# Experts' outputs added to rows in memory by an adding indirect transfer, in place of a store, a zero fill and a last combining stage

## The diff under test

- The rows after the mixers are also stored to a buffer in memory, `sums_d`, while merge runs. `ys_d`, its zero fill at the start of the kernel and the combining stage are gone.
- The route stage gives, for each place of each block, the token or a mark for an empty place, and the gate of that place. Empty places are left out of the gather (beyond the bounds) and go to 128 dummy rows of `sums_d` in the add.
- The gate is multiplied into the hidden rows in the rounds. The y of each round is added to its tokens' rows by an indirect transfer with an add, issued by GpSimd, which also waits for its landing.
- The first gather and the first load of down weights are issued in the route stage.
- A last stage copies `sums_d` to the outputs, memory to memory.

```diff
 def merge_and_route(nc, k, io):
                 def store(i):
+                    sp.wait_ge(s_h, i + 1)
+                    sp.dma_start(dram_rows(k.sums, i), k.h[0:rows_of(i), ORDER[i], :]).then_inc(s_start, 16)
                     sp.wait_ge(s_xn, i + 1)
                     sp.dma_start(dram_rows(k.xn, i), xn[0:rows_of(i), i % 2, :]).then_inc(s_st[i % 2], 16)
...
+            @block.gpsimd
+            def _(pool):
+                pool.memset(k.x, 0.0).then_inc(q_zero, 1)
+                pool.wait_ge(q_zero, 1)
+                pool.wait_ge(q_order, 1)
+                pool.tensor_copy(k.x_row[:], k.order[:, 0, 0:1]).then_inc(q_row, 1)
+                pool.wait_ge(q_row, 1)
+                pool.indirect_dma_start(out=k.x, out_offset=None, in_=k.xn,
+                                        in_offset=bass.IndirectOffsetOnAxis(ap=k.x_row[:], axis=0),
+                                        bounds_check=TOKENS - 1, oob_is_err=False).then_inc(k.s_x, 16)
...
 def experts(nc, k, io):
-        def times_up(dve):
-            return dve.tensor_tensor(hid[:], hid[:], k.ps[:, 3, :], ALU.mult)
+        def times_up(dve, e):
+            gate = k.gate[:, e:e + 1] if isinstance(e, int) else k.gate[:, bass.ds(e, 1)]
+            return dve.scalar_tensor_tensor(out=hid[:], in0=hid[:], scalar=gate, in1=k.ps[:, 3, :], op0=ALU.mult, op1=ALU.mult)
...
+        def gather_rows(pool, index, landed):
+            pool.indirect_dma_start(out=x[:], out_offset=None, in_=k.xn, in_offset=bass.IndirectOffsetOnAxis(ap=index, axis=0),
+                                    bounds_check=TOKENS - 1, oob_is_err=False).then_inc(landed, 16)
+
+        def add_rows(pool, index, landed):
+            pool.indirect_dma_start(out=k.sums, out_offset=bass.IndirectOffsetOnAxis(ap=index, axis=0), in_=y[:], in_offset=None,
+                                    bounds_check=TOKENS + BLOCK - 1, compute_op=ALU.add).then_inc(landed, 16)
...
-                def store(p):
-                    sp.wait_ge(s_yk, p + 2)
-                    sp.sem_inc(s_go, 1)
-                    sp.dma_start(one(ys, p), y[:]).then_inc(s_ys, 16)
...
-                with pool.Fori(0, E) as e:
+                pool.sem_inc(s_free, 1)
+                pool.wait_ge(s_xt, 2)
+                pool.tensor_copy(row[:], k.order[:, 1, 0:1]).then_inc(s_row, 1)
+                pool.wait_ge(s_row, 1)
+                gather_rows(pool, row[:], s_x)
+                with pool.Fori(2, E) as e:
                     pool.wait_ge(s_xt, e + 1)
-                    pool.tensor_copy(row[:], k.order[:, bass.ds(e, 1)]).then_inc(s_row, 1)
-                    pool.wait_ge(s_row, e + 1)
+                    pool.tensor_copy(row[:], k.order[:, bass.ds(e, 1), 0]).then_inc(s_row, 1)
+                    pool.wait_ge(s_row, e)
                     pool.sem_inc(s_gp, 1)
-                    pool.indirect_dma_start(out=x[:], out_offset=None, in_=k.xn,
-                                            in_offset=bass.IndirectOffsetOnAxis(ap=row[:], axis=0)).then_inc(s_x, 16)
+                    gather_rows(pool, row[:], s_x)
+                    pool.tensor_copy(y_row[:], k.order[:, bass.ds(e - 2, 1), 1]).then_inc(s_y_row, 1)
+                    pool.wait_ge(s_y_row, e - 1)
+                    pool.wait_ge(s_yk, e)
+                    pool.sem_inc(s_gp, 1)
+                    add_rows(pool, y_row[:], s_sum)
+                    pool.wait_ge(s_sum, 16 * (e - 1))
+                    pool.sem_inc(s_free, 1)
+                for p in (E - 2, E - 1):
+                    pool.tensor_copy(y_row[:], k.order[:, p, 1:2]).then_inc(s_y_row, 1)
+                    pool.wait_ge(s_y_row, p + 1)
+                    pool.wait_ge(s_yk, p + 2)
+                    add_rows(pool, y_row[:], s_sum)
+                    pool.wait_ge(s_sum, 16 * (p + 1))
+                    pool.sem_inc(s_free, 1)
...
                 def output(e):
                     act.wait_ge(s_use2, e * HB + HB)
-                    act.wait_ge(s_ys, e * 16)
+                    act.wait_ge(s_free, e)
                     keep_y(act).then_inc(s_yk, 1)
...
-def combine(nc, k, io):
...
+def copy_out(nc, k, io):
+    done = k.sem("o_out")
+    with nc.Block() as block:
+        @block.sync
+        def _(sp):
+            for n in range(2):
+                half = slice(SEQ // 2 * n, SEQ // 2 * (n + 1))
+                sp.dma_start(k.y_rows[half], k.sums[NS + SEQ // 2 * n:NS + SEQ // 2 * (n + 1)]).then_inc(done, 16)
+            sp.dma_start(io["y_sample"].rearrange("b t d -> (b t) d"), k.sums[0:NS]).then_inc(done, 16)
+            sp.wait_ge(done, 48)
```

More of the change, by code:

```diff
@@ L38 @@
 SPARE = 16
+BEYOND = 4096
 EARLY = 2
@@ L99, in constant_table @@
     ids = np.stack([NS + P * (i - 1) + t if i else t for i in ORDER], 1)
-    put("token", ids)
+    put("token1", ids + 1)
+    put("dummy", TOKENS + t[:, None] + 1)
     put("places", row * np.arange(BLOCK)[None])
@@ L480, in project @@
         meta_kT = sb("meta_kT", [P, HEADS, META])
-        zeros = k.cat[:, KD, W:D]
         def staging(p):
@@ L522, in project @@
         s_rest, s_gqk, s_ach = sem("p_rest"), sem("p_gqk"), sem("p_ach")
-        s_zero, s_spare, s_back = sem("p_zero"), sem("p_spare"), sem("p_back")
+        s_back = sem("p_back")
         s_tab, s_con, s_rows, s_qp, s_sp, s_qd, s_nq = (sem("p_tab"), sem("p_con"), sem("p_rows"), sem("p_qp"), sem("p_sp"),
@@ L612, in _ @@
             def _(pool):
[L613 to L617, removed]
                 pool.wait_ge(s_rows, 2)
@@ L623, in _ @@
                     r.gather(pool, n)
-                pool.wait_ge(s_spare, 16)
             @block.tensor
@@ L1774, in places @@
             for j in range(2):
-                dve.tensor_scalar(self.hot[:, j, i, :], routing(k, "places"), self.shift[:, j, i:i + 1], routing(k, "token")[:, i:i + 1],
-                                  ALU.is_equal, ALU.mult)
+                dve.tensor_scalar(self.hot[:, j, i, :], routing(k, "places"), self.shift[:, j, i:i + 1], None, ALU.is_equal)
 def merge_and_route(nc, k, io):
@@ L1824, in merge_and_route @@
         s_ch, s_st = sem("m_ch"), [sem("m_st0"), sem("m_st1")]
+        s_start = sem("m_start")
         x_rows = io["x_prompt"][0].rearrange("(i p) d -> i p d", p=P)
@@ L1872, in _ @@
                 sp.wait_ge(s_first, 32)
+                sp.wait_ge(s_start, 16 * TILES)
                 sp.wait_ge(s_st[0], 16 * 5)
@@ L2137, in merge_and_route @@
         merging.close()
+        k.x, k.y, k.w2 = k.cat[:, 0, :], k.cat[:, 2, :], k.cat[:, 3:7, :]
+        k.x_row = k.held.enter_context(nc.sbuf_tensor("x_row", [P, 1], U32, side="right"))
+        k.s_x, k.s_w2 = nc.alloc_semaphore("e_x_"), nc.alloc_semaphore("e_w2_")
         k.first_h13 = k.held.enter_context(nc.sbuf_tensor("first_h13", [P, 2, KD, DE], F32R, side="right"))
@@ L2143, in merge_and_route @@
         lead = sb("r_lead", [P, 2, T])
-        slot_f = sb("r_slot_f", [P, 2, T])
         spare_f, spare_e = sb("r_spare_f", [1, SPARE, E]), sb("r_spare_e", [1, SPARE])
-        whose = sb("r_whose", [P, 2, T, E + SPARE], F32R)
-        gsum = sb("r_gsum", [P, 2, T])
+        B = E + SPARE
+        whose, token_of = sb("r_whose", [P, 2, T, B], F32R), sb("r_token_of", [P, 2, T, B], F32R)
+        gate_of = sb("r_gate_of", [P, 2, T, 2, B], F32R)
+        beyond = sb("r_beyond", [P, 2, B])
+        gsum, gates = sb("r_gsum", [P, 2, T]), sb("r_gates", [P, 2, T])
+        gate_h, gate_l = sb("r_gate_h", [P, 2, T], F32R), sb("r_gate_l", [P, 2, T], F32R)
         q_cnt, q_extra, q_start, q_whose, q_ot = sem("q_cnt"), sem("q_extra"), sem("q_start"), sem("q_whose"), sem("q_ot")
-        COUNT, START, SUM = 1, 2, 3
+        q_zero, q_order, q_row, q_gate, q_gs = sem("q_zero"), sem("q_order"), sem("q_row"), sem("q_gate"), sem("q_gs")
+        COUNT, START, SUM, GATE = 1, 2, 3, 5
         with nc.Block() as block:
@@ L2175, in _ @@
                     choosing.tt(block_of[:, j], block_of[:, j], e_of[:, j], ALU.add)
[L2176 to L2180, removed]
+                    choosing.tt(whose[:, j], routing(k, "blocks").unsqueeze(1).to_broadcast([P, T, B]),
+                                block_of[:, j].unsqueeze(2).to_broadcast([P, T, B]), ALU.is_equal)
+                    dve.tensor_tensor(token_of[:, j], whose[:, j].bitcast(F32), routing(k, "token1").unsqueeze(2).to_broadcast([P, T, B]),
+                                      ALU.mult).then_inc(q_whose, 1)
                 chain.link(dve.tensor_copy(starts[0:1], k.ps[0:1, START, 0:2 * E]))
@@ L2188, in _ @@
                 dve.wait_ge(q_ot, 1)
-                dve.tensor_copy(k.order[:], k.ps[:, SUM, 0:E + SPARE])
+                found = k.ps[:, SUM, 0:B]
+                dve.tensor_scalar(beyond[:, 0], found, 0.5, float(BEYOND), ALU.is_lt, ALU.mult)
+                chain.link(dve.tensor_scalar(beyond[:, 1], found, 0.5, routing(k, "dummy"), ALU.is_lt, ALU.mult))
+                dve.scalar_tensor_tensor(out=k.order[:, :, 0], in0=found, scalar=-1.0, in1=beyond[:, 0], op0=ALU.add,
```

(109 more changed lines are left out.)

1 line of the change is left out of this document (removed).

## The computation

```python
def grouped_experts(xf, eidx, gates, w1, w3, w2):
    ...
    xb = x_pad[slot_tok].reshape(n_blk, MOE_BLOCK, d)

    def run(args):
        xblk, ei = args
        h = jax.nn.silu(xblk @ w1[ei]) * (xblk @ w3[ei])
        return h @ w2[ei]

    yb = lax.map(run, (xb, blk_expert)).reshape(cap, d)
    contrib = yb[dest] * gate_s[:, None].astype(yb.dtype)
    return jnp.zeros((n, d), yb.dtype).at[tok_s].add(contrib)

# in reference(), with hp the rows after the mixers:
    hp = hp + hier_moe(rms_norm(hp, norm2[l]), ...)
```

## Baseline

| what | value |
| --- | --- |
| median time of three runs | 1906.9 us |
| the profiled execution's own span | 1898.6 us |
| TensorE busy over the span | 1635.4 us, 86% |
| GpSimd copies of an index column, 32 of them | mean 2530 ns, from 0.18 to 3.72 us |
| 1305 to 1850 us (expert rounds) | PE busy 541.13 of 545 us, granted clock 0.99, DMA share 0.96, 387 GB/s |
| 1850 to 1899 us (the end) | DMA share 0.75, 276 GB/s |
| last copy of y begins / first gather of combine / end | 1850.14 / 1856.74 / 1898.6 us |
| start to start of the down product's matmuls, 1841.9 to 1847.2 us | 0.43 us, before 1837 us and after 1848 us 0.23 us |

### One profiled run, no edit

The page is one execution under the profiler, slowest core; times in us unless marked ns, Lnnn a source line. Parts: engine busy times, 40 slices in busy tenths (PEclk is TensorE's granted clock), DMA queues, the critical chain, the costliest instruction groups (busy, mean ns, idle before and its releaser), DMA issues. The chain is left out here.

```text
span 1898.6 us, 37282 instructions
## 1 busy us (share of the span) xinstructions
PE 1635.4 (86%) x15058; PEld 1277.9 (67%) x15058; DVE 1292.4 (68%) x1743; ACT 855.2 (45%) x1358; POOL 383.0 (20%) x353
## 2 busy tenths in 40 slices
PE   6879899999478889688889699659999999999990
PEld 3647676788357777456656488448888888888870
DVE  6447342044668787679885555678898898898854
ACT  5341302132122323243434554337878787787750
POOL 0002122200213333223333000001121112221203
PEclk8989999999568999899999899869999999999995
DMA  9539599713878999999999624069999999999947
GB/s 339 186 112 359 220 347 375 292 50 127 303 263 336 383 352 419 384 344 365 379 369 382 247 89 157 28 240 358 400 410 410 403 410 405 410 409 406 407 183 285
DMA packets 108656, 585.89 MB, mean 309 GB/s; under 512 B 14673, under 2 KB 20081, under 8 KB 55537
## 3 DMA queue, kind: packets, MB, share of 16 engines
q0 software_dynamic: 46608, 304.43, 42.0%
q1 hardware_dynamic: 61920, 279.59, 37.5%
HBM read 538.00 MB, written 45.97 MB: 308 GB/s over the span
## 5 line engine op out<-in xcount | busy, mean ns | idle before, releaser
L2309 DVE TENSOR_TENSOR e_l<-first_w,first_h 128x1024 fp32r<-128x1024 f32 x256 | 294.7, 1218 | 9.7 <-ACT first_h L2306 7.4
L2306 ACT CAST first_h<-first_w 128x1024 fp32r<-128x1024 f32 x248 | 242.9, 1053 | 43.0 <-DMA first_w<-in_w_gate 28.2
L2268 PE MATMUL ps<-first_h,e_xh 128*128 128x512 f32 x512 | 205.4, 401 | 3.6 <-DVE e_xl L2318 3.6
L2269 PE MATMUL ps<-e_l,e_xh 128*128 128x512 f32 x512 | 203.0, 396 | 0.0
L2270 PE MATMUL ps<-first_h,e_xl 128*128 128x512 f32 x512 | 200.9, 392 | 0.0
L644 PE MATMUL ps<-wh,xh 128*128 128x512 f32 (+1 forms) x432 | 183.8, 426 | 6.2 <-DVE wl L879 6.2
L2387 POOL COPY e_row<-order 128x1 uint32 x32 | 81.0, 2530 | 513.8 <-PE ps L2276 417.3
L645 PE MATMUL ps<-wl,xh 128*128 128x512 f32 (+1 forms) x432 | 174.8, 405 | 0.0
L646 PE MATMUL ps<-wh,xl 128*128 128x512 f32 (+1 forms) x432 | 174.6, 404 | 0.0
L2315 DVE TENSOR_TENSOR e_l<-e_w,e_h 128x1024 fp32r<-128x1024 f32 x128 | 148.2, 1220 | 8.1 <-ACT e_h L2312 8.1
L387 DVE STREAM_TRANSPOSE first_w<-first_w 128x2048 f32<-128x2048 f32 x53 | 121.4, 2298 | 6.5 <-DMA first_w<-in_cache_k,rows 6.3
(11 more groups left out here) (363 smaller groups left out, 3203.6 us busy)
## 6 DMA issues: line engine op xcount, KB each, us to landing
e_w<-in_w_down SPq DMA_DIRECT2D x32, 2048.0 KB, 9.0
first_w<-in_w_up SPq DMA_DIRECT2D x62, 1024.0 KB, 7.9
first_w<-in_w_gate SPq DMA_DIRECT2D x62, 1024.0 KB, 10.9
cat<-in_w_in SPq DMA_DIRECT2D x8, 2048.0 KB, 13.0
ys_d<-e_y SPq DMA_DIRECT2D x32, 512.0 KB, 10.1
ys_d<-cat POOLq DMA_DIRECT2D x1, 8192.0 KB, 32.6
kT<-in_x_prompt SPq DMA_DIRECT2D x8, 512.0 KB, 8.2
first_w<-in_w_out SPq DMA_DIRECT2D x4, 1024.0 KB, 10.5
```

What stands on the lines that cost most here:

```text
L2268: pe.matmul(out, high, w_high, start=first, stop=False)
L2269: pe.matmul(out, high, w_low, start=False, stop=False)
L2306: return act.copy(h13[:, :, kk, :], w13[:, :, kk, :])
L2309: return dve.tensor_tensor(l13[:, :, kk, :], w13[:, :, kk, :], h13[:, :, kk, :].bitcast(F32), ALU.subtract)
```

## A guess before measuring

A ring of waits bounds each round: 30.3 us, some 2.8 for the clock, 3 off, taken as 30; 12 over 18.0 in 29 rounds gives +350 us, the end -15. Forecast 2245 us, between 2090 and 2440; slower 0.90.

## On the chip

Run time went up by 12.5%.

The changed kernel takes 2144.36 us (median of 6 runs, 2130.86 to 2182.46), the kernel before 1905.78 us: a ratio of 1.1248, 95% interval [1.1194, 1.1302], about 239 us slower. The run of 2182.46 us counts as a slow one, over 1.5% above the fastest, and is left out of the ratio. The profiled execution of after has a span of 2150.7 us, that of before 1898.6 us.

What follows compares the result with a forecast made beforehand.

Steps and rivals of the forecast that it cites:

- The ring: Expert rounds: turn, down product, copy of y, add landed, gather landed, next turn, passed one after another once a round.
- The size of the ring: Length of one expert round in the changed kernel: 30 us, an estimate, against 18.0 before, in 29 rounds: +350 us.
- the price of the add: Landing time of GpSimd's adding transfer of y in each round, taken as 10.1 us.
- The stand-in: A plain store of y in the kernel before, landing in 10.1 us, used in place of the add's landing.
- The clock term: Slower matmuls after TensorE idles in a round: some 2.8 us more in the ring.
- the prediction's row: Profile row of the kernel before, giving the down product in a round as 5.8 us.
- TensorE's clock: TensorE idles near 10 us each round; after 3.42 us idle a matmul took 0.76 us instead of 0.39.
- The end and the start: After the last y: about 33 us instead of 48, so -15; route and zero fill: a few us, both directions.
- The strongest way to the other side: Add and gather together land within some 6 us, ring fits 18 us: near 1890 us; faster 0.07, same 0.03.

## Looking back

### Why the kernel became slower, and where the prediction was right and wrong

**The main cause.** GpSimd issues both the gather of rows and the add of y, and in the changed order it waits until the add of expert e-2 has landed before it may issue the gather of e+1. TensorE turns the rows of an expert before it does the down product that gives the next y. So each round has to pass add, gather, transposes, down product and copy of y one after another: 27.46 us on average instead of 18.16, over 29 rounds 269.7 us. Shifting the add and its wait by one loop step, with every transfer kept, gave a round of 18.95 us and 1909.1 us instead of 2144.4: 235 of the 239 us. Putting one such wait into the kernel before, with its plain store and no add, gave 2142.5 us. The wait at this place makes the loss by itself, and moving it away removes nearly all of the loss.

**The ring, and its links: right in kind.** The prediction named this ring (turn, down product, copy of y, add landed, gather landed) and its order before the run, and forecast a slower kernel. The trace has each link end to end: in the round from 1719.75 to 1747.50 us the add took 6.34 us, the way to the gather's issue 1.98, the gather 8.27, the transposes 1.67, the down product 7.52, the copy of y 1.01 and the way to the next add 0.96, together 27.75. The Trainium skill has this reading in "Perfetto Trace Analysis", section Roofline: if matmul and memory utilization are both low, the kernel is bound by latency. The trace agrees in so far as both fell together: in the rounds TensorE's busy share went from 99% to 76% and the DMA share from 0.96 to 0.74.

**The size of the ring: too long.** The term that was mis-sized is the price of the add. It was taken as 10.1 us, the landing of the plain store in the kernel before, and 3 us were then taken off the whole ring for skipped rows and freer DMA engines. The add landed in 6.2 us (median), the gather in 7.8 instead of 9.2: 5.3 us less in all, not 3. The stand-in was wrong in two ways that partly cancel, which is luck. Most of its 10.1 us was time beside weight loads on full DMA engines: in the kernel before, the first 29 stores landed in 7.4 to 11.3 us, and the last three, with nothing else moving (202 GB/s over 2.6 us is their own 512 KB), in 2.6. With the gather of the kernel before held behind its store, the same store took 2.6 to 2.7 us and 8.0 to 10.0 in turn, with the DMA engines half busy or full during the two that were looked at. And the add costs more than a store: in the changed kernel it takes 6.2 us even where hardly anything else moves. The windows view of one of its landings (stretch, its length, busy time of PE, PEld, DVE, ACT and POOL, granted clock, DMA share, GB/s; 86 GB/s over 6.3 us is its own 512 KB):

```profile
1719.80:1726.10 6.30, 6.30 (x29) 5.07 (x28) 6.04 (x7) 6.30 (x8) 1.55 (x1) 1.00 0.57 86
```

The clock term was too large as well: in the round above the down product took 7.5 us where the prediction's row has 5.8, so 1.7 us more, and 2.8 us more were forecast for the ring. The other way went a start that the prediction left out: the first round took 43.43 us, and the other 28 took 26.89 on average. The sum of 30 us a round and +350 us became 27.5 and +270, the time 2144 instead of 2245 us, in the lower part of the stated 2090 to 2440.

**TensorE's clock: right in kind.** After idling 6.98 us before the transposes, the first matmul of the down product took 0.78 us where it takes 0.39 at the upper of the two levels (2.4 GHz), and the granted clock of the rounds fell from 0.99 to 0.88. This is a consequence that lengthens the ring, not a cause of its own.

**The end and the start: right.** From the last copy of y to the end it was 48.5 us and is 31.1, 17.4 less where 15 were forecast. For the stages ahead of the rounds a few us in both directions were forecast, and up to the gather of expert 2 it is 3.3 us more.

**The strongest way to the other side** was a ring that fits into the old round, near 1890 us, and it asked for add and gather to land within some 6 us together. They took 14.0 (6.2 and 7.8), so it did not come about. Even with the ring open, by the add one step later, the kernel was not faster: 1909.1 us against 1904.7. A plain write in place of the add, which leaves out the sum, then gave 1890.6 us. With the DMA engines full in both, they moved 376 GB/s with the add and 386 with the plain write, so the adding takes DMA time from the weights, a term that the prediction did not have inside a round.

**Is the wait needed at all?** The Trainium skill, "DMA: Bandwidth & Descriptors", section Rules for kernel authors, says that an accumulating transfer reads its destination and writes it later, so that a write landing in between is lost, and tells one to wait for the earlier transfer. All kernels here with an add wait for its landing before the next add, so no run shows such a loss. What the runs show is that the place of the wait decides its price: ahead of the next gather it cost 235 us more than with add and wait one step later, where GpSimd waits ahead of the next gather for the turned rows and no longer for the landing.

**What stays open.** With the landing awaited behind the next gather (2011.4 us, one run) long rounds and rounds of 18.2 us took turns, and why was not settled. The rounds with the add one step later take 18.95 us against 18.16 before. A plain write at that place brings 0.53 of that back. The remaining 0.26 us a round, 7.5 us in all, of which 4.5 lie in the first of the 29 rounds (22.37 us against 17.87), were not taken apart.

### What to carry to other kernels

When a queue gets a second transfer with a wait for its landing, follow what stands behind that wait in the same queue: if the data for the next round's first step is issued there, and that step comes before the one which releases the wait, the round cannot be shorter than the sum of these landings and the steps between them (here 27.75 us), even where every engine has idle time. Move the wait to where its event is already due (here one loop step), before pricing the transfers themselves. Do not carry a landing read from a stretch with full DMA engines into one where they will be idle: here the same store took some 10 us in the one and 2.6 in the other. And price an add by a row of an add.

### What the runs showed of the hardware that was not expected

- The same 512 KB store landed in 10.1 us (median of 32) in the kernel before, with the DMA engines 96% busy in the rounds, and in 2.6 us where nothing else moved (the last three). With the gather held behind it, landings of 2.6 to 2.7 and 8.0 to 10.0 us took turns in one run.
- An indirect transfer with an add has a price of its own: with hardly anything else moving it landed in 6.3 us and the plain write of the same rows in 3.4 (DMA share 0.57 and 0.39); its issue on GpSimd took 1.61 us against 1.05, the next step began 7.01 us after the issue against 4.08, and off the critical ring it still cost about 0.5 us a round (376 against 386 GB/s with the DMA engines full).
- Gathers issued some 2.7 us behind an add took 11.5 to 14.7 us and 4.5 to 5.7 us in turn, against 7.8 (median) when the add had landed; of the two looked at, the slow one ran on full DMA engines (share 1.03), the fast one did not (0.84).
